# Writing the row maximum of an attention with its sign turned, in one VectorE operation

**Profile.** How to read it: one execution, slowest core, us unless ns; L and a number is a source line. 1 busy time by engine, 2 the same in 40 slices (tenths; PEclk the granted TensorE clock), 3 DMA queues, 4 the chain that set the end, 5 groups by cost and what they waited for, 6 DMA issues and landing times. The chain is left out here.

```text
span 4113.7 us, 61089 instructions
## 1 busy us (share of the span) xinstructions
PE 3526.5 (86%) x26603; PEld 3211.0 (78%) x26603; DVE 2033.5 (49%) x2978; ACT 891.8 (22%) x1664; POOL 109.2 (3%) x51
## 2 busy tenths in 40 slices
PE   7988589878999999989977777787666899999996
PEld 7977279767999999979964444554445899999996
DVE  4416765546323232452126788988866532322235
ACT  1006311122101010120024444443322220101011
POOL 0010000001000000110000000000000100000001
PEclk9998589988999999989976788888778899999998
DMA  3110000011111111122200000002111111111111
GB/s 99 47 31 33 5 4 4 33 50 28 47 42 47 42 46 44 45 75 74 69 23 1 1 1 1 1 1 51 40 66 31 31 42 47 42 47 42 47 43 48
DMA packets 245728, 151.04 MB, mean 37 GB/s; under 512 B 33701, under 2 KB 239930, under 8 KB 244698
## 3 DMA queue, kind: packets, MB, share of 16 engines
q1 hardware_dynamic: 244504, 146.92, 12.0%
q10 hardware_dynamic: 962, 0.20, 0.0%
HBM read 127.08 MB, written 19.79 MB: 36 GB/s over the span
## 5 line engine op out<-in xcount | busy, mean ns | idle before, releaser
L239 PE MATMUL psum<-rounded,rounded 128*128 128x364 f32 x13464 | 2271.9, 330 | 65.9 <-DVE rounded L320 31.1
L239 PEld LDWEIGHTS psum<-rounded,rounded 128*128 128x128 f32 x13464 | 2256.0, 189 | 76.1 <-issue 64.4
L786 ACT ACTIVATE arena<-psum 128x1092 f32<-128x1092 f32 x64 | 69.3, 1083 | 1194.2 <-PE psum L239 1194.2
L800 DVE CAST rounded<-arena 128x1092 fp32r<-128x1092 f32 x64 | 46.7, 729 | 529.4 <-ACT arena L789 529.4
L2132 PE MATMUL psum<-arena 128*128 128x128 f32 (+2 forms) x1424 | 240.1, 323 | 63.4 <-ACT arena L2199 58.8
L2132 PEld LDWEIGHTS psum<-arena 128*128 128x128 f32 (+1 forms) x1424 | 215.2, 231 | 89.6 <-issue 43.8
L225 DVE TENSOR_TENSOR rounded<-arena,rounded 128x1024 fp32r<-128x1024 f32 x187 | 274.5, 1468 | 6.5
L1554 PE MATMUL psum<-arena 64*64 64x64 f32 x8160 | 256.9, 220 | 23.8 <-POOL arena L1738 12.5
L1554 PEld LDWEIGHTS psum<-arena 64*64 64x64 f32 x8160 | 246.3, 136 | 35.3 <-DVE arena L1691 18.2
L223 DVE CAST rounded<-arena 128x1024 fp32r<-128x1024 f32 x187 | 131.0, 700 | 244.2 <-PE psum L239 230.0
L2363 DVE MAX8 arena<-arena 128x8 f32<-128x384 f32 (+6 forms) x224 | 246.1, 1099 | 3.9
(11 more groups left out here) (231 smaller groups left out, 2590.9 us busy)
## 6 DMA issues: line engine op xcount, KB each, us to landing
arena<-in_w_ff_up SPq DMA_DIRECT2D x128, 256.0 KB, 3.2
arena<-in_w_ff_down SPq DMA_DIRECT2D x128, 256.0 KB, 3.0
arena<-in_w_in_odd SPq DMA_DIRECT2D x44, 256.0 KB, 3.2
arena<-in_w_in_even SPq DMA_DIRECT2D x40, 256.0 KB, 3.4
x_kept<-arena SPq DMA_DIRECT2D x2, 4368.0 KB, 12.5
arena<-x_kept SPq DMA_DIRECT2D x2, 4368.0 KB, 13.2
arena<-in_x_prompt SPq DMA_DIRECT2D x1, 4096.0 KB, 18.8
arena<-in_cache_c_v SPq DMA_DIRECT2D x4, 1024.0 KB, 7.7
```

Of the source, the lines that this page charges most:

```text
L239: last = nc.tensor.matmul(m.ps[:, out:out + TB], rounded(m, w)[:, k, :], rounded(m, x(k))[:, b * TB:(b + 1) * TB], start=(k == 0 and n == ...
```

**Old kernel.**

- time, median of 3 runs: 4119.67 us (4119.44 to 4125.68)
- span of the profiled execution (the page gives no other time for it): 4113.7 us
- TensorE matmul busy: 3526.5 us (86%)
- VectorE busy: 2033.5 us (49%)
- ScalarE busy: 891.8 us (22%)
- VectorE busy from 2124 to 2224 us: 47.56 of 100 us
- VectorE busy from 2324 to 2424 us: 84.63 of 100 us
- VectorE busy from 2724 to 2824 us: 88.16 of 100 us
- VectorE busy from 2824 to 2924 us: 92.77 of 100 us

**Reference program.**

```python
def diff_attention(q, k, v, q_pos, lam, subln_g, lam_init):
    ...
        s = jnp.einsum('bqhmd,bshmd->bhmqs', qb, k).astype(jnp.float32) * HEAD_DIM ** -0.5
        dist = jnp.abs(pb[:, None] - k_pos[None, :]).astype(jnp.float32)
        s = s - slopes[None, :, None, None, None] * dist
        ...
        p = jax.nn.softmax(jnp.where(allowed, s, -jnp.inf), axis=-1)
        attn = p[:, :, 0] - lam * p[:, :, 1]
        return jnp.einsum('bhqs,bshe->bqhe', attn.astype(v.dtype), v)

def dsa_attention(q, k, v, q_idx, k_idx, w_idx, q_pos):
    n_sel = min(TOPK_MAX, L // 4)
    ...
        score = jnp.einsum('bqhd,bsd->bqhs', qib, k_idx).astype(jnp.float32) * IDX_DIM ** -0.5
        index = jnp.einsum('bqhs,bqh->bqs', jax.nn.relu(score), wb.astype(jnp.float32)) * IDX_HEADS ** -0.5
        ...
        top_val, top_idx = lax.top_k(index, n_sel)
        ...
        p = jax.nn.softmax(s, axis=-1)
        o = jnp.einsum('bqkgs,bqskd->bqkgd', p.astype(v.dtype), vs)
```

**Change tried.** The reduce that finds the row maximum has `negate=True` and writes to `low`, the column that the exponential reads. The separate sign turn, the wait between the two and the column `top` are gone, and the semaphore of the two steps has one step.

```diff
-    top = small[:, 48:50]
...
-            self.V = {h: Steps(nc, f"{name}_dve{h}", ["max", "low"]) for h in units}
+            self.V = {h: Steps(nc, f"{name}_dve{h}", ["low"]) for h in units}
...
     def maximum(dve, t, i, h):
         r = i + t.round
         dve.wait_ge(t.f.P[h].sem, t.f.P[h].done(r, "scores"))
-        nc.vector.tensor_reduce(top[:, h:h + 1], m.ps[:, h * 1024:h * 1024 + t.nk], AX.X, ALU.max)\
-            .then_inc(*t.f.V[h].step("max"))
-        dve.wait_ge(t.f.V[h].sem, t.f.V[h].done(r, "max"))
-        nc.vector.tensor_scalar(low[:, h:h + 1], top[:, h:h + 1], -1.0, None, ALU.mult)\
+        nc.vector.tensor_reduce(low[:, h:h + 1], m.ps[:, h * 1024:h * 1024 + t.nk], AX.X, ALU.max, negate=True)\
             .then_inc(*t.f.V[h].step("low"))
```

**Effect.** Change in run time: -0.43%.

The changed kernel takes 4102.67 us (median of five executions, 4100.08 to 4103.30) against 4122.49 us for the kernel before in the same comparison (five executions, 4119.44 to 4125.68). The ratio is 0.9957, with a 95% interval of 0.9946 to 0.9968, so the gain is 13 to 22 us. The profiled execution took 4103.3 us and has a span of 4101.4 us. In a later comparison 22 executions of the kernel before had a median of 4120.44 us (4113.18 to 4127.48).

The account below looks back on a forecast made before the run. VectorE was taken to pace most of the second layer's attention, the scores-to-exponential chain its first twelve rounds. Savings of about 22 us, less one for waits, gave 4098.5 us, range 4093 to 4110 us.

Parts of the forecast that it names:

- The price of one sign turn: Selection rounds of the second layer's attention: without the sign turn, 0.18 us less of VectorE's stream per unit.
- All selection rounds paced by VectorE: Prompt rounds with a selection: 104 of 136 units save 0.18 us each, 18.7 us, less 1.5 us for the smallest tiles.
- The earlier exponential in the first twelve rounds: Rounds without selection: exponential 0.19 us earlier, 2.3 us for each round's first unit, perhaps 1 us for the second.
- The sample's eight units: Attention of the sample: its eight units give up to 1.5 us.
- A reduce made slower by turning the sign: Rival: reduce 30% longer, 35 us added to 115.6 us, kernel about 4133 us; slower by over 0.2%: chance 0.05.

**Why the prediction was right, and which of its terms was not.**

The forecast was a gain of 21 us, to 4098.5 us, with a range of 4093 to 4110 us. Measured were 4102.67 us, ratio 0.9957 (0.9946 to 0.9968), about 18 us less. The direction and the mechanism held; the largest term of the sum was too large.

**The main cause.** The separate sign turn is gone, and with it 0.19 us of VectorE's stream and 0.20 us ahead of the exponential in a unit. The sign turn had to wait for the reduce's result: it started 1.12 to 1.13 us after the start of a reduce of 896 keys, where an operation that doesn't wait starts at 1.01 us. In the traces the change is worth 9.4 us in the rounds that VectorE paces: 7.8 us in the six tiles of the first attention that have a selection beside them (257.4 to 249.6 us, means of two traces each) and 1.6 us in the rounds of the last prompt tile of the second attention (87.50 to 85.92 us). In the latter the length follows VectorE's stream alone: it was again 87.50 us when the old sign turn stayed in the stream and nothing read it, although the exponential was released by the reduce, and 85.93 us when ScalarE turned the sign, although the exponential came no earlier. In the six tiles of the first attention most of it is the stream's: with the old sign turn left in the stream they were back at 254.94 us, two thirds of the way, and with the sign turned by ScalarE they kept the whole gain (249.05 us). The other part is the earlier exponential, where the chain from scores to exponential sets the pace: 4.3 us in the first three tiles and 1.5 us in the sample. With the exponential released early and the old sign turn left in the stream these stages still gained 2.9 and 1.8 us. Most of the gain comes from rounds with a selection: with the change made only in the 28 units that have none beside them, the kernel took 4117.12 us, 3.3 us less than the kernel before (4120.44 us in that comparison).

**The price of one sign turn: right.** Forecast were 0.18 us of VectorE's stream for each unit. The next maximum starts 1.01 us after the reduce's start instead of 1.20, and the last prompt tile gives (87.50 - 85.92) / 8 = 0.20 us for a unit. With an operation of the same size in its place that waits for nothing the tile took 86.44 us: two thirds of the price is the wait, one third the operation.

**All selection rounds paced by VectorE, 104 x 0.18 us less 1.5 us, 17.2 us: wrong.** The forecast took the full price for every unit of the prompt rounds in which VectorE also runs a selection, less a little for the smallest tiles. It gave 9.4 us in 56 of the 104 units. The other 48, in the six earlier prompt tiles of the second attention, gave nothing: 363.5 us before, 364.3 us after (means of two traces), with the index ahead of each tile. The forecast was read from one tile of the first attention where VectorE ran back to back. In the rounds of these six tiles VectorE was busy nearly as much, 91% of the time against 94% in the first attention's six. But what it saved there became idle time: it was busy 8.3 us less in these rounds and idle 9.1 us more (means of two traces), and the waits that grew in the attention are those for TensorE (from 116.1 to 123.9 us ahead of the reduce, from 26.5 to 33.5 us ahead of the scaling). TensorE has more to do there: it is busy 37.24 of 48.21 us in the tile shown below, 34.49 of 49.81 us in the tile that the forecast was read from. In some of these tiles its granted clock also changed. The four rounds of one such tile (768 keys), in the kernel before and then in the kernel after:

```profile
2572.72:2620.93 48.21, 37.24 (x223) 27.60 (x222) 46.35 (x80) 20.68 (x50) 0.00 (x0) 0.86 0.00 1
```

```profile
2561.80:2613.42 51.62, 42.15 (x223) 28.66 (x222) 44.99 (x71) 20.68 (x50) 0.00 (x0) 0.76 0.00 1
```

VectorE had 1.36 us less to do and the tile took 3.4 us longer, at a granted clock of 0.76 instead of 0.86. The second traces have the same order, 49.57 us at 0.82 before and 51.66 us at 0.76 after. Another tile (384 keys) went the other way, from 36.14 and 37.34 us at 0.66 and 0.59 to 33.54 and 32.93 us at 0.73 and 0.78. Over the six tiles this adds up to nothing. That the clock is the reason isn't shown for the six together: in the second traces TensorE was busy 201.3 us in their rounds before and 200.3 us after, and these took 255.7 and 254.9 us, although VectorE had 8.6 us less to do.

**The earlier exponential in the first twelve rounds, forecast 3.3 us: 4.3 us.** In the second of these three tiles, with the granted clock at 0.50 throughout, four rounds went from 19.72 to 18.76 us, 0.24 us a round. The third tile gave 2 to 3 us, in the first trace at a granted clock of 0.84 instead of 0.65; part of that is the clock's and not the chain's.

**The sample's eight units, forecast up to 1.5 us: 1.5 us.** All of it lies in the second attention (72.9 to 71.3 us), none in the first (103.9 to 104.1 us). **A reduce made slower by turning the sign, the rival forecast: no.** It takes 851 ns where it took 850.

**What stays open.** The stages add up to 13.4 us, the low end of what the times give (13 to 22 us); the two traces of the kernel before lie 6.3 us apart in the attention, so the remaining 4 us can't be placed. That the forecast of 21 us came so near to the measured 18 is in part luck: its term for the rounds with a selection (17.2 us) was almost twice what the stages show there (9.4 us). Nor do the whole times divide the gain as the stages do. With the old sign turn left unread in VectorE's stream the kernel took 4105.48 us, 15.0 us less than the kernel before, so most of the gain stayed with the exponential released early. With the sign turned by ScalarE it took 4115.24 us, 5.2 us less, though ScalarE then had 28 us more to do. In the trace of the first of these, 5.2 us of the gain lies in the six tiles of the second attention that gave the full change nothing; with an operation that waits for nothing in the sign turn's place these tiles took 361.2 us, again less than with none (364.3 us). The two traces of the kernel before lie 5.3 us apart in these tiles, and TensorE's clock takes another course there in each of these kernels. Whether the earlier exponential would be worth that much at an equal clock wasn't settled.

**Starting behind a reduce.** Behind a reduce of 896 keys an operation that waits for its result starts 1.13 us after the reduce's start, one that doesn't at 1.01 us. The Trainium skill, "VectorE: DVE Perf Modes", section "The DRAIN you can't avoid", says of a chain of copies that a semaphore between them costs nothing extra, since the pipeline has to empty anyway. Behind this reduce the trace does not agree, and the measurement decides; no run here has such a chain of copies. The maximum that follows the reduce starts at 1.01 us, 0.08 us before the reported end of the reduce at 1.09 us. The Trainium skill, "Perfetto Trace Analysis", section "DVE / Act Engine Instruction", says that the end which the profiler reports is the acknowledged write, while the next instruction may start to fetch once the one before has finished executing. The trace agrees: that start lies ahead of the reported end.

**What to carry to other kernels.**

A tiny operation that needs the result of the one ahead of it on the same engine can cost more than its row shows (0.15 us here): of 0.19 us 0.12 to 0.13 was the wait and 0.06 the operation. Fold it into its producer, if that takes a flag (the reduce lost nothing by it), or put work between the two that waits for nothing, which no run here tried.

Ahead of multiplying a saving by a count, read for each kind of round which wait ends last: one back-to-back timeline of one kind does not speak for the other. A busy share doesn't tell the kinds apart: 91% in the rounds that gave nothing, 94% in those that gave 7.8 us. And where TensorE works in bursts, read its granted clock by stage, and in more than one trace of the same kernel.

**What the runs showed of the hardware.**

Behind the reduce of 896 keys VectorE starts an operation that depends on nothing 0.08 us ahead of the reduce's reported end (1.01 against 1.09 us), and one that waits for its result 0.04 us behind it (1.13 us). Turning the sign in the reduce cost nothing that shows (851 against 850 ns).

TensorE's granted clock takes different courses in the same tile, between two executions of one kernel too. In the tile of 768 keys the first matmuls of the scores ran at the full 2.4 GHz in the first trace of the kernel before (granted clock 1.00 from 2568.20 to 2572.72 us), and in the kernel after the clock fell to 1.2 GHz in that stretch (0.75 from 2556.00 to 2561.80 us), behind an equal pause of 2.04 us. In the second trace of the kernel before it fell there as well (0.76 from 2573.00 to 2577.56 us), so that the fall can't be put down to the change. TensorE's timeline of the kernel before, first trace, then of the kernel after, then of the kernel before, second trace:

```profile
2570.24 1.56 PE L2090 MATMUL psum<-arena 64*128 64x512 f32 x8 [2.04 <-ACT arena L2182]
2571.73 0.39 PE L2094 MATMUL psum<-arena 128*128 128x512 f16 x1
```

```profile
2558.03 2.16 PE L2089 MATMUL psum<-arena 64*128 64x512 f32 x8 [2.04 <-ACT arena L2181]
2560.13 0.61 PE L2093 MATMUL psum<-arena 128*128 128x512 f16 x1
```

```profile
2574.18 1.77 PE L2090 MATMUL psum<-arena 64*128 64x512 f32 x8 [2.04 <-ACT arena L2182]
2575.89 0.61 PE L2094 MATMUL psum<-arena 128*128 128x512 f16 x1
```

A little later in the same tile, stretches of 3 us in which TensorE is busy throughout have a granted clock of 1.00 in the first trace of the kernel before, and of 0.50 in the kernel after and in the second trace of the kernel before:

```profile
2578.00:2581.00 3.00, 3.00 (x21) 1.66 (x19) 2.90 (x6) 1.01 (x3) 0.00 (x0) 1.00 0.00 0
```

```profile
2567.50:2570.50 3.00, 3.00 (x11) 1.91 (x12) 2.93 (x4) 0.87 (x2) 0.00 (x0) 0.50 0.00 0
```

```profile
2582.50:2585.50 3.00, 3.00 (x13) 2.16 (x14) 2.93 (x4) 1.33 (x4) 0.00 (x0) 0.50 0.00 0
```

21 matmuls are counted in the stretch at the one level, 11 and 13 at the other.
